# A transformer block on eight cores: the stage ahead of attention reordered, part of the output projection moved into attention, softmax sums broadcast before they are inverted

## The chip, the cores and the metric

The kernel runs on the 8 cores of one Trainium2 chip, one program on each core, with no exchange between the cores. The metric is the device time of the slowest core, in microseconds (us). One execution was profiled; its rows are those of core 4, the slowest one, where no other core is named.

## What is computed

One block of a streaming encoder over 1024 tokens of width 1024 (float32), and a final norm. The reference, cut to what matters:

```python
mod = (silu(c) @ w_ada + b_ada)                     # 1024 -> 6 x 1024
sh1, sc1, gt1, sh2, sc2, gt2 = split(mod, 6)
h = rmsnorm(x, g_mix) * (1 + sc1) + sh1
proj = h @ w_in                                     # q 256 | latent 128 | key rope 64 | pool 512
y_mla = mla_mixer(...)                              # 4 heads, chunk-causal softmax over the latents
y_pool = pool_mixer(...)                            # 4 groups, trailing means over 2, 4, 8, 16 tokens
x = x + gt1 * (concat([y_mla, y_pool]) @ w_o)
h = rmsnorm(x, g_ffn) * (1 + sc2) + sh2
x = x + gt2 * ((silu(h @ w_gate) * (h @ w_up)) @ w_down)   # d_ff 2816
return rmsnorm(x, g_final)
```

In `mla_mixer`, q and the latents get a norm of their own, the scores are `q_lat . c_kv + q_rope . k_rope`, the softmax weights multiply the latents, and `w_uv` lifts the result of each head to 128 columns.

## The kernel before

**Tiling.** Each core owns 128 tokens. It computes the latents and rope keys of all 1024 tokens (its own tile stands at place 1), and q, the pooled part, attention, output projection and FFN for its own 128. Every core reads all weights.

**The weight stream.** Big weights come in 59 pieces of 1 MB (`STREAM`) through a ring of 9 slots (`RING`). SyncE issues piece i as soon as piece i - 9 has been used (`piece`, L289 to L297). The order is: scale 1 (`SC1`, 4 pieces), shift 1 (`SH1`, 4), scale 2 (`SC2`, 4), gate 1 (`GT1`, 4), two pieces of `w_o`, shift 2 (`SH2`, 4), gate 2 (4), then 22 pieces of gate and up weights and 11 of down weights. The other half of `w_o` lies in a tile of its own, `WO`.

**Who reads the modulation.** TensorE multiplies `SC1`, `SH1` and gate 2. VectorE reads `SC2`, `GT1` and `SH2` itself: `mod_sums(n)` (L737) takes the next n of 24 half pieces, each 128x1024. Items 0 to 7 (`SC2`) and 16 to 23 (`SH2`) are products with the broadcast conditioning vector `CB` and a row sum (L756), items 8 to 15 (`GT1`) add a scaled tile to `SUMG` (L750). The program places the 24 items by hand between the steps of VectorE's queue, in the counts 2, 4, 1, 1, 2, 3, 3, 2, 6. Every second item frees a ring slot.

**The stage ahead of attention.** TensorE projects keys and latents (`project`, L991), forms token sums of squares, the shift columns, and the broadcast of the conditioning vector (`CDIAG`, L1022, which ScalarE copies to `CB`, L472). Then follow the q projection (L1031), the shift row (L1034), three of four pooled input groups (`pool_inputs`, L1044), transposes of x (L1053), q's transposes (L1057), the fourth pooled group, and q's projections (L1063, L1068). ScalarE takes the squares of q (L481) and of the eight latent tiles (L484); VectorE makes one joint inverse root for the eight latent tiles and q (`RSKQ`, L763 to L768) after `mod_sums(2)`, then scales the latents (L769). Tile `KRB` (L785) is the first of the low halves that the split matmuls of the scores read.

**Attention**, written out by hand per head on every engine. TensorE: `scores`, `turn` (transposes of the weights), `inverse_sums` (L1132), `values` (L1139), `up_values` (L1146). VectorE: `row_max`, `inverse_sum` (reciprocal of the 128 row sums and a diagonal matrix from it, L808 and L809), half of the copies of the turned weights, `latent_out` (L821). ScalarE: the exponential, the other copies, `sums_wide` (the broadcast of the inverted sums from PSUM to `RB`, L531), `head_out`.

**After attention.** TensorE multiplies by `w_o` in four pieces (L1187), two pooled ones first (`WO_ORDER`), with the gate row (`gate`, L961) after the third. The gate row needs `SUMG` complete, its high half from ScalarE (`GATEHI`, L563) and its low half from GpSimd (`GATELO`, L429); behind this GpSimd splits the final gain (L434, L435) and then the even FFN pieces (`RINGHI`, L439). VectorE finishes `mod_sums`, forms scale and shift 2 (L851 to L853), then the residual (`GATED` L860, `X` L861), norm, `XN` (L867). After the transposes the FFN runs (L1250, L1234, L1284), each product as three products of split halves.

## Time and profile before

| what | us |
|---|---|
| median of 3 runs (lowest, highest) | 260.37 (258.74, 260.52) |
| the profiled execution | 258.86 |
| its span, core 4 (the slowest) | 257.1 |
| its span, fastest core (core 2) | 253.1 |
| TensorE busy | 228.5 (89%) |
| VectorE busy | 207.9 (81%) |
| ScalarE busy | 86.0 (33%) |
| GpSimd busy | 103.6 (40%) |
| mean DMA rate | 290 GB/s |

The span is from the first to the last instruction; 1.8 us of the execution lie outside it. The execution that was profiled is 1.5 us below the median. Times within the span are given as us from its start. The shares of busy time are averages over stages of different kinds, so each stage has to be looked at by itself.

### The profile page before, as it was taken

The numbers are of one execution on the slowest core, as the hardware profiler recorded it, in microseconds if no ns is written. First come the engines' busy times: TensorE is split into PE (matmuls) and PEld (weight loads), VectorE is DVE, ScalarE is ACT, GpSimd is POOL, SyncE is SP. The second block draws the span as 40 slices with busy tenths as digits, with TensorE's granted clock in tenths as the row PEclk, the third lists the DMA queues.
The fourth block names the chain that finished last, engine by engine and source line by source line (L and its number), as shares of the span: only waits on it lengthen the run. The fifth ranks groups of instructions, "written<-read, shape, count | busy, mean of one in ns | idle before, by whom it ended". The sixth has DMA issues, their size and how long they took to land.

```text
span 257.1 us, 3120 instructions; the slowest of 8 cores (253.1 to 257.1 us)
## 1 busy us (share of the span) xinstructions
PE 228.5 (89%) x1120; PEld 178.8 (70%) x1120; DVE 207.9 (81%) x287; ACT 86.0 (33%) x161; POOL 103.6 (40%) x99
## 2 busy tenths in 40 slices
PE   6779999699589998799959999999999999999970
PEld 6558887369578777744424867788888888888850
DVE  0573776494999899999489999989999999999923
ACT  2024330044147442310219652333333334333011
POOL 4000000005906880046330964355556565555421
PEclk9799999769979999998876888888888888888886
DMA  5999999999999999999999999999999999980002
GB/s 124 302 323 343 345 334 348 334 334 356 335 343 322 306 325 345 330 356 331 327 308 256 364 277 263 363 263 356 335 310 367 330 321 354 309 265 10 0 1 82
DMA packets 17312, 74.52 MB, mean 290 GB/s; under 512 B 2312, under 2 KB 2440, under 8 KB 12816
## 3 DMA queue, kind: packets, MB, share of 16 engines
q1 hardware_dynamic: 17296, 74.31, 88.6%
q8 instruction: 9, 0.15, 0.2%
q14 instruction: 7, 0.06, 0.1%
HBM read 73.78 MB, written 0.52 MB: 289 GB/s over the span
## 4 chain that ended last, share of the span: by engine, by line
PE 57%; DMA 19%; DVE 15%; SPq 3%; ACT 2%; issue 2%; DVEq 0%
PE PS L1234 25%; PE PS L1284 13%; DMA XT<-in_x_t 10%; DMA RING<-in_stream 9%; PE PS L1187 6%; DVE SUMG L750 4%; PE PS L1250 3%; DVE RING L756 2%; DVE NEGM L800 1%; PE PS L1044 1%; PE PS L943 1%; PE PS L961 1%; PE PS L1259 1%; SPq L294 1%; DVE PT L813 1%
## 5 line engine op out<-in xcount | busy, mean ns | idle before, releaser
L874 DVE TENSOR_TENSOR RINGLO<-RING,RINGHI 128x1024 fp32r<-128x1024 f32 (+1 forms) x74 | 95.6, 1344 | 0.0
L439 POOL TENSOR_SCALAR RINGHI<-RING 128x1024 fp32r<-128x1024 f32 (+1 forms) x38 | 64.2, 1706 | 55.7 <-PE PS L1234 28.2
L573 ACT ACTIVATE RINGHI<-RING 128x1024 fp32r<-128x1024 f32 (+1 forms) x36 | 32.4, 960 | 11.2 <-PE PS L1284 11.2
L1234 PE MATMUL PS<-RINGLO,H2THI 128*128 128x512 f32 x80 | 35.9, 449 | 0.0
L1234 PE MATMUL PS<-RINGHI,H2THI 128*128 128x512 f32 x80 | 34.6, 433 | 0.0
L1234 PE MATMUL PS<-RINGHI,H2TLO 128*128 128x512 f32 x80 | 34.6, 433 | 0.0
L756 DVE SCALAR_TENSOR_TENSOR RING<-RING,CB 128x1024 f32<-128x1024 f32 x16 | 25.0, 1609 | 0.4 <-DMA RING<-in_stream 0.4
L991 PE MATMUL PS<-WKVS,XT 128*128 128x192 f32 x128 | 23.5, 336 | 1.1 <-DMA XT<-in_x_t 1.1
L991 PEld LDWEIGHTS PS<-WKVS,XT 128*128 128x128 f32 x128 | 21.4, 195 | 3.5 <-issue 2.3
L372 POOL MEMSET SUMG<- 128x1024 f32 x1 | 1.0, 959 | 52.8 <-PE PS L991 52.8
L1234 PEld LDWEIGHTS PS<-RINGLO,H2THI 128*128 128x128 f32 x80 | 17.5, 218 | 3.9 <-DVE RINGLO L874 0.4
L1234 PEld LDWEIGHTS PS<-RINGHI,H2TLO 128*128 128x128 f32 x80 | 17.4, 218 | 3.6
L1234 PEld LDWEIGHTS PS<-RINGHI,H2THI 128*128 128x128 f32 x80 | 17.5, 219 | 3.5 <-issue 0.3
L1284 PE MATMUL PS<-RINGLO,ATHI 128*128 128x512 f32 x44 | 19.2, 437 | 0.0
L1284 PE MATMUL PS<-RINGHI,ATLO 128*128 128x512 f32 x44 | 19.0, 433 | 0.0
L1284 PE MATMUL PS<-RINGHI,ATHI 128*128 128x512 f32 x44 | 19.0, 433 | 0.0
L593 ACT ACTIVATE SG<-PS 128x256 f32<-128x256 f32 x11 | 4.2, 383 | 43.3 <-PE PS L1234 41.8
L943 PE MATMUL PS<-RING,CREP 128*32 128x512 f32 x64 | 9.6, 726 | 1.7 <-DMA RING<-in_stream 1.7
L1284 PEld LDWEIGHTS PS<-RINGHI,ATLO 128*128 128x128 f32 x44 | 9.6, 218 | 2.0
L1284 PEld LDWEIGHTS PS<-RINGHI,ATHI 128*128 128x128 f32 x44 | 9.6, 218 | 1.9
L1284 PEld LDWEIGHTS PS<-RINGLO,ATHI 128*128 128x128 f32 x44 | 9.6, 218 | 1.9
L460 ACT ACTIVATE XSQ<-XT 128x2048 f32<-128x2048 f32 x4 | 7.6, 1910 | 9.1 <-DMA XT<-in_x_t 9.1
(236 smaller groups left out, 377.4 us busy)
## 6 DMA issues: line engine op xcount, KB each, us to landing
RING<-in_stream SPq DMA_DIRECT2D x58, 512.0 KB, 15.0
RING<-in_stream SPq DMA_DIRECT2D x26, 1024.0 KB, 22.9
XT<-in_x_t SPq DMA_DIRECT2D x4, 1024.0 KB, 19.7
RING<-in_stream SPq DMA_DIRECT2D x16, 256.0 KB, 10.6
WPI<-in_w_pin SPq DMA_DIRECT2D x2, 1024.0 KB, 18.4
WO<-in_w_o SPq DMA_DIRECT2D x2, 1024.0 KB, 15.2
WQ<-in_w_q SPq DMA_DIRECT2D x1, 1024.0 KB, 38.9
WKV<-in_w_kv SPq DMA_DIRECT2D x1, 768.0 KB, 8.3
```

The costliest lines, as they stand in the source:

```text
L439: make_hi(pool, n, lambda hi, raw: pool.tensor_scalar(hi, raw, 1.0, 0.0, ALU.mult, ALU.add).then_inc(S["w_pool"], 1))
L460: act.activation(XSQ[:, q % 2], XT[:, q], ACT.Square).then_inc(S["squared"], 1)
L573: make_hi(act, n, lambda hi, raw: act.activation(hi, raw, ACT.Copy).then_inc(S["w_act"], 1))
L750: then(dve.scalar_tensor_tensor(SUMG[:], tile, CS[:, k:k + 1], SUMG[:], ALU.mult, ALU.add))
L756: ins = dve.scalar_tensor_tensor(tile, tile, 1.0, CB[:], ALU.mult, ALU.mult, accum_out=CSUM[:, int(m == SH2), k:k + 1])
L874: dve.tensor_tensor(RINGLO[:, slot, cols], RING[:, slot, cols], RINGHI[:, n % HI_SLOTS, cols].bitcast(F32), ALU.subtract).then_inc(S["w_lo ...
L943: ins = pe.matmul(PS[32 * g:32 * g + 32, SUM_BANK[i], :], CREP[:, 2 * q + par, :], w[:, par, half(hf)], start=(q == 0), stop=(q == 3), til ...
L991: ins = pe.matmul(PS[:, t // 2, (t % 2) * KV:(t % 2 + 1) * KV], XT[:, q, a, tok(t)], WKVS[:, 2 * q + a], start=(q == 0 and a == 0 and t % ...
L1187: ins = pe.matmul(PS[:, hf, :], Y[:, 2 * q + a], w[:, a, half(hf)], start=(z == 0 and a == 0), stop=(z == 3 and a == 1))
L1234: ins = pe.matmul(PS[:, GU_BANK[j % 3], :], H2T[a][:, 4 * kh + k], w[b][:, k], start=(kh == 0 and k == 0 and z == 0), stop=(kh == 1 and k ...
L1250: ins = pe.matmul(PS[:, GU_BANK[0], :], H2T[a][:, 4 * kh + k], w[b][:, k], start=(kh == 0 and k == 0 and z == 0), stop=(kh == 1 and k == 3 ...
L1284: ins = pe.matmul(PS[:, hf, :], AT[x_][:, f], w[y_][:, b % 4], start=(f == 0 and z == 0), stop=(f == FT - 1 and z == 2))
```

## The change

It has these parts:

1. `CDIAG` is formed first on VectorE, its broadcast matmuls stand where ten idle matmuls (`keep_busy(10)`) stood on TensorE, and ScalarE copies `CB` early. `project(3, ...)` runs to its end ahead of the shift sums. The transposes of x stand ahead of the q projection.
2. The inverse root is split: q's alone (128x1) ahead of the shift copy; that of the latents after their squares. ScalarE now scales and transposes q first and squares the latents behind it. `mod_sums(2)` ahead of the root and `mod_sums(4)` behind it are gone. The reduction to `SHPART` becomes three adds.
3. `pool_inputs(2)` moves behind q's transposes, `pool_inputs(3)` behind q's projections.
4. In attention ScalarE makes the diagonal from the sums themselves, TensorE broadcasts it (`sum_rows`), and VectorE takes the reciprocal of the 128x128 result in PSUM (`latent_out`). `inverse_sum` and `sums_wide` are gone, and `values` no longer waits for `RB`.
5. `mix_out(0)` and `mix_out(1)`, the pooled pieces of `w_o`, stand inside attention, behind `sum_rows(3)` and behind `values(3)`.
6. The 24 items of `mod_sums` are placed in the counts 3, 1, 2, 2, 2, 1, 13.

The diff, cut to its core:

```diff
--- before.py
+++ after.py
+            if q == 1:
+                act.wait_ge(S["cb_done"], 1)
+                for hf in range(2):
+                    act.activation(CB[:, half(hf)], PS[:, CB_BANK[hf], :], ACT.Copy).then_inc(S["cb_ready"], 1)
...
-        act.wait_ge(*used("ada", 4 * SH1 + 3))
-        act.wait_ge(S["sc_sel"], 4)
-        act.activation(EV[:], PS[:, SUM_BANK[0], :], ACT.Copy).then_inc(S["ev_ready"], 1)
-
-        act.wait_ge(S["cb_done"], 1)
-        for hf in range(2):
-            act.activation(CB[:, half(hf)], PS[:, CB_BANK[hf], :], ACT.Copy).then_inc(S["cb_ready"], 1)
-
         act.wait_ge(S["rs_ready"], 1)
         for t in range(NT):
             act.wait_ge(S["k_done"], t // 2 + 1)
             act.activation(TMO[:, t], PS[:, t // 2, (t % 2) * KV:(t % 2 + 1) * KV], ACT.Copy, scale=NEWT[:, 2, t:t + 1]).then_inc(S["k_out"], 1)
 
+        act.wait_ge(*used("ada", 4 * SH1 + 3))
+        act.wait_ge(S["sc_sel"], 4)
+        act.activation(EV[:], PS[:, SUM_BANK[0], :], ACT.Copy).then_inc(S["ev_ready"], 1)
...
         act.wait_ge(S["q_done"], 1)
-        act.activation(JUNK[:], PS[:, 4, 0:QR], ACT.Square, accum_out=SSKQ[:, NT:]).then_inc(S["kvq_ss"], 1)
-        act.wait_ge(S["latents_ready"], 1)
-        for t in range(NT):
-            act.activation(CKV[:, t], TMO[:, t, 0:LAT], ACT.Square, accum_out=SSKQ[:, t:t + 1]).then_inc(S["kvq_ss"], 1)
-        act.wait_ge(S["rskq_ready"], 1)
+        act.activation(JUNK[:], PS[:, 4, 0:QR], ACT.Square, accum_out=SSKQ[:, NT:]).then_inc(S["q_ss"], 1)
+        act.wait_ge(S["rsq_ready"], 1)
         act.activation(CQ[:], PS[:, 4, 0:QR], ACT.Copy, scale=RSKQ[:, NT:]).then_inc(S["cq_ready"], 1)
         act.wait_ge(S["cq_T"], 1)
         for r in range(2):
             ins = act.activation(CQT[:, r], PS[:, 5, r * P:(r + 1) * P], ACT.Copy, scale=CC[:, C_GQ + r:C_GQ + r + 1])
         ins.then_inc(S["cqt_ready"], 1)
+        act.wait_ge(S["latents_ready"], 1)
+        for t in range(NT):
+            act.activation(CKV[:, t], TMO[:, t, 0:LAT], ACT.Square, accum_out=SSKQ[:, t:t + 1]).then_inc(S["kv_ss"], 1)
...
+            if h >= 2:
+                act.wait_ge(S["rb_done"], h - 1)
+            act.wait_ge(S["exp_done"], h + 1)
+            act.activation(DIAG[:, h % 2], IDENT[:], ACT.Copy, scale=SUM[:, h:h + 1]).then_inc(S["diag_ready"], 1)
...
-        def sums_wide(h):
-            act.wait_ge(S["rb_done"], h + 1)
-            if h >= 2:
-                act.wait_ge(S["ol_ready"], h - 1)
-            act.activation(RB[:, h % 2], PS[:, HEAD_BANK[h % 2], 2 * P:3 * P], ACT.Copy).then_inc(S["rb_out"], 1)
...
+        dve.wait_ge(S["act_silu"], 1)
+        dve.wait_ge(S["pool_const"], 1)
+        dve.tensor_tensor(CDIAG[:], across(IDENT[:], KT, P), over(CS[:], KT, P), ALU.mult).then_inc(S["cdiag_ready"], 1)
...
-        dve.tensor_reduce(SHPART[:], SHP[:].rearrange("p k n -> p n k"), AX.X, ALU.add).then_inc(S["shp_ready"], 1)
+        then(dve.tensor_tensor(SHP[:, 0:4], SHP[:, 0:4], SHP[:, 4:8], ALU.add))
+        then(dve.tensor_tensor(SHP[:, 0:2], SHP[:, 0:2], SHP[:, 2:4], ALU.add))
+        dve.tensor_tensor(SHPART[:], SHP[:, 0], SHP[:, 1], ALU.add).then_inc(S["shp_ready"], 1)
+
+        dve.wait_ge(S["q_ss"], 1)
+        then(dve.tensor_scalar(NV[:, 0, NT:], SSKQ[:, NT:], 1.0 / QR, EPS, ALU.mult, ALU.add))
+        inverse_root(RSKQ[:, NT:], (NV[:, 0, NT:], NV[:, 1, NT:]))
+        dve.sem_inc(S["rsq_ready"], 1)
...
-        mod_sums(2)
-
-        dve.wait_ge(S["kvq_ss"], NT + 1)
-        dve.tensor_scalar(NV[:, 0, 0:NT], SSKQ[:, 0:NT], 1.0 / LAT, EPS, ALU.mult, ALU.add)
-        then(dve.tensor_scalar(NV[:, 0, NT:], SSKQ[:, NT:], 1.0 / QR, EPS, ALU.mult, ALU.add))
-        inverse_root(RSKQ[:], (NV[:, 0], NV[:, 1]))
-        dve.sem_inc(S["rskq_ready"], 1)
+        dve.wait_ge(S["kv_ss"], NT)
+        then(dve.tensor_scalar(NV[:, 0, 0:NT], SSKQ[:, 0:NT], 1.0 / LAT, EPS, ALU.mult, ALU.add))
+        inverse_root(RSKQ[:, 0:NT], (NV[:, 0, 0:NT], NV[:, 1, 0:NT]))
+        dve.sem_inc(S["rskv_ready"], 1)
+        dve.wait_ge(S["rskv_ready"], 1)
         dve.tensor_tensor(CKV[:], TMO[:, :, 0:LAT], over(RSKQ[:, 0:NT], NT, LAT), ALU.mult).then_inc(S["kv_ready"], 1)
-        mod_sums(4)
-
 
         dve.wait_ge(S["qr_done"], 1)
...
-        mod_sums(1)
+        mod_sums(3)
...
-        def inverse_sum(h):
-
-            dve.wait_ge(S["exp_done"], h + 1)
-            if h >= 2:
-                dve.wait_ge(S["rb_done"], h - 1)
-            then(dve.reciprocal(RSUM[:, h:h + 1], SUM[:, h:h + 1]))
-            dve.tensor_scalar(DIAG[:, h % 2], IDENT[:], RSUM[:, h:h + 1], None, ALU.mult).then_inc(S["diag_ready"], 1)
...
-            dve.wait_ge(S["rb_out"], h + 1)
+            dve.wait_ge(S["rb_done"], h + 1)
+            then(dve.reciprocal(RB[:, h % 2], PS[:, HEAD_BANK[h % 2], 2 * P:3 * P]))
...
         mod_sums(1)
         row_max(0)
         row_max(1)
-        inverse_sum(0)
         turned(0)
         mod_sums(2)
         row_max(2)
-        inverse_sum(1)
         latent_out(0)
         turned(1)
-        mod_sums(3)
+        mod_sums(2)
         row_max(3)
-        inverse_sum(2)
         latent_out(1)
         turned(2)
-        inverse_sum(3)
-        mod_sums(3)
+        mod_sums(2)
         latent_out(2)
         turned(3)
-        mod_sums(2)
+        mod_sums(1)
         latent_out(3)
 
-        mod_sums(6)
+        mod_sums(13)
...
-        keep_busy(10)
+        pe.wait_ge(S["cdiag_ready"], 1)
+        for hf in range(2):
+            ins = pe.matmul(PS[:, CB_BANK[hf], :], ONES[:], CDIAG[:, 4 * hf:4 * hf + 4], start=True, stop=True)
+        ins.then_inc(S["cb_done"], 1)
         for q in range(3):
             project(q, range(0, 3))
+            if q == 1:
+                pe.wait_ge(S["cb_ready"], 2)
...
-        project(3, range(3, 5))
+        project(3, range(3, NT))
         for q in range(4):
             sums(0, q)
         shift_columns()
-        pe.wait_ge(S["cdiag_ready"], 1)
-        for hf in range(2):
-            ins = pe.matmul(PS[:, CB_BANK[hf], :], ONES[:], CDIAG[:, 4 * hf:4 * hf + 4], start=True, stop=True)
-        ins.then_inc(S["cb_done"], 1)
-        project(3, range(5, NT))
+
+        pe.wait_ge(S["k_out"], NT)
+        for k in range(KT):
+            ins = pe.transpose(PS[:, k // 4, tok(k % 4)], XT[:, k // 2, k % 2, tok(1)], IDENT[:])
+        ins.then_inc(S["x_T"], 1)
...
-        for g in range(3):
+        for g in range(2):
             pool_inputs(g)
 
-        for k in range(KT):
-            ins = pe.transpose(PS[:, k // 4, tok(k % 4)], XT[:, k // 2, k % 2, tok(1)], IDENT[:])
-        ins.then_inc(S["x_T"], 1)
         pe.wait_ge(S["cq_ready"], 1)
         for r in range(2):
             ins = pe.transpose(PS[:, 5, tok(r)], CQ[:, tok(r)], IDENT[:])
         ins.then_inc(S["cq_T"], 1)
-        pool_inputs(3)
+        pool_inputs(2)
...
+        pool_inputs(3)
...
-            pe.wait_ge(S["rb_out"], h + 1)
...
-        pe.wait_ge(S["py_ready"], 1)
-        for z, q in enumerate(WO_ORDER):
+        def mix_out(z):
+
+            q = WO_ORDER[z]
+            if z == 0:
+                pe.wait_ge(S["py_ready"], 1)
...
+        sum_rows(3)
+        mix_out(0)
+        up_values(2)
+        values(3)
+        mix_out(1)
+        up_values(3)
+        mix_out(2)
+        gate(0, 0)
+        gate(0, 1)
+        mix_out(3)
```

**VectorE, from the fourth head's sums to the end of the modulation sums, before.** `RING,CSUM` and `SUMG` are items of `mod_sums`, `OL` is `latent_out`, `PT` the turned weights.

```order
L808 RECIPROCAL RSUM<-SUM 128x1
L809 TENSOR_SCALAR DIAG<-IDENT,RSUM 128x128
L750 SCALAR_TENSOR_TENSOR SUMG<-RING,CS,SUMG 128x1024 x3
L821 SCALAR_TENSOR_TENSOR OL<-PS,CC,RB 128x128
L813 COPY PT<-PS 128x512
L756 SCALAR_TENSOR_TENSOR RING,CSUM<-RING,CB 128x1024 x2
L821 SCALAR_TENSOR_TENSOR OL<-PS,CC,RB 128x128
L756 SCALAR_TENSOR_TENSOR RING,CSUM<-RING,CB 128x1024 x6
```

The same place after the change, from the items ahead of the third `OL`:

```order
L750 SCALAR_TENSOR_TENSOR SUMG<-RING,CS,SUMG 128x1024 x2
L807 RECIPROCAL RB<-PS 128x128
L810 SCALAR_TENSOR_TENSOR OL<-PS,CC,RB 128x128
L801 COPY PT<-PS 128x512
L750 SCALAR_TENSOR_TENSOR SUMG<-RING,CS,SUMG 128x1024
L807 RECIPROCAL RB<-PS 128x128
L810 SCALAR_TENSOR_TENSOR OL<-PS,CC,RB 128x128
L750 SCALAR_TENSOR_TENSOR SUMG<-RING,CS,SUMG 128x1024 x5
L756 SCALAR_TENSOR_TENSOR RING,CSUM<-RING,CB 128x1024 x8
```

Behind the last `OL` stood 6 items, now there are 13; ahead of it, in these rows, stood 5 and now 3 stand there.

**TensorE, from the values of the third head to the third piece of the output projection, before.** `RING,Y` are the pooled pieces of `w_o`, `PT,CKV` the values, `OL,WUV` is `up_values`.

```order
L1139 MATMUL PS<-PT,CKV 128x128 x8
L1123 MATMUL PS<-IDENT,PR 128x128 x8
L1132 MATMUL PS<-DIAG,ONES 128x128
L1146 MATMUL PS<-OL,WUV 128x128
L1139 MATMUL PS<-PT,CKV 128x128 x8
L1146 MATMUL PS<-OL,WUV 128x128
L1187 MATMUL PS<-RING,Y 128x512 x8
L1187 MATMUL PS<-WO,Y 128x512 x4
```

After the change:

```order
L1122 MATMUL PS<-PT,CKV 128x128 x8
L1107 MATMUL PS<-IDENT,PR 128x128 x8
L1116 MATMUL PS<-DIAG,ONES 128x128
L1150 MATMUL PS<-RING,Y 128x512 x4
L1129 MATMUL PS<-OL,WUV 128x128
L1122 MATMUL PS<-PT,CKV 128x128 x8
L1150 MATMUL PS<-RING,Y 128x512 x4
L1129 MATMUL PS<-OL,WUV 128x128
L1150 MATMUL PS<-WO,Y 128x512 x4
```

One pooled piece stands ahead of the last values, one behind them; the third piece follows directly.

**ScalarE, ahead of attention, before.** `JUNK` is the square of q, `CKV,SSKQ` the squares of the latents, `CQT` the transposed q, `U` the pooled inputs.

```order
L481 ACTIVATE JUNK,SSKQ<-PS 128x256
L484 ACTIVATE CKV,SSKQ<-TMO 128x128 x8
L486 ACTIVATE CQ<-PS,RSKQ 128x256
L489 ACTIVATE CQT<-PS,CC 128x128 x2
L493 ACTIVATE U<-PS 128x288 x2
```

After the change:

```order
L481 ACTIVATE JUNK,SSKQ<-PS 128x256
L483 ACTIVATE CQ<-PS,RSKQ 128x256
L486 ACTIVATE CQT<-PS,CC 128x128 x2
L490 ACTIVATE CKV,SSKQ<-TMO 128x128 x8
L494 ACTIVATE U<-PS 128x288
```

The eight squares moved from ahead of `CQ` to behind `CQT`, which waits for TensorE's transposes.

## Rows read from the trace of the kernel before

**Rows 1.** The chain of work that ended last, core 4: start us, us, what

```profile
107.95 2.29 DVE RING L756 x4
...
111.05 11.79 PE PS L1187 x24
...
138.11 6.52 PE PS L1250 x24
...
217.29 31.52 PE PS L1284 x120
```

**Rows 2.** Stretches, core 4: us, busy PE, PEld, DVE, ACT, POOL, PEclk, DMA share, GB/s

```profile
120.00:130.00 10.00, 10.00 (x34) 4.00 (x32) 6.21 (x11) 2.27 (x5) 2.33 (x3) 0.81 1.00 311
...
230.00:240.00 10.00, 10.00 (x40) 8.31 (x39) 10.00 (x13) 2.19 (x4) 7.39 (x8) 0.81 0.07 24
```

**Rows 3.** Timeline of core 4 ahead of attention: start us, us, engine, line [idle before]

```profile
60.85 6.04 PE L1044 MATMUL PS<-HT,WPI 128*128 128x144 f32 x48
...
61.05 0.36 DVE L732 COPY SHIFT<-PS 128x192 f32<-128x192 f32 x1 [3.75 <-PE PS L1034]
...
62.71 0.31 ACT L484 ACTIVATE CKV<-TMO 128x128 f32<-128x128 f32 x1 [1.50 <-DVE TMO L735]
...
66.48 0.69 DVE L765 TENSOR_SCALAR NV<-SSKQ 128x8 f32<-128x8 f32 x1
...
71.45 0.47 ACT L486 ACTIVATE CQ<-PS,RSKQ 128x256 f32<-128x256 f32 x1 [6.30 <-DVEq L768]
...
79.84 1.28 DVE L785 TENSOR_TENSOR KRB<-PS,KRA 64x512 fp32r<-64x512 f32 x2
```

**Rows 4.** The instructions on tile WPI, core 4

```profile
L319 SPq DMA_DIRECT2D WPI<-in_w_pin x1: 507/507/507, 39.7 to 39.7; - x1
...
DMA to landing us min/median/max: 16.8/18.4/19.9
```

**Rows 5.** Timeline of core 4 in attention

```profile
94.14 0.15 DVE L808 RECIPROCAL RSUM<-SUM 128x1 f32<-128x1 f32 x1
...
101.08 0.28 DVE L809 TENSOR_SCALAR DIAG<-IDENT,RSUM 128x128 f32<-128x128 f32 x1
...
102.63 4.03 DVE L750 SCALAR_TENSOR_TENSOR SUMG<-RING,CS,SUMG 128x1024 f32<-128x1024 f32 x3
...
107.41 0.49 PE L1146 MATMUL PS<-OL,WUV 128*128 128x128 f32 x2 [1.30 <-DVE OL L821]
```

**Rows 6.** Timeline of core 4 from the last latents to the residual

```profile
110.16 0.35 DVE L821 SCALAR_TENSOR_TENSOR OL<-PS,CC,RB 128x128 f32<-128x128 f32 x1
...
112.46 2.53 POOL L429 TENSOR_TENSOR GATELO<-SUMG,GATEHI 128x1024 fp32r<-128x1024 f32 x1 [15.54 <-ACT GATEHI L563]
...
112.71 3.36 DVE L756 SCALAR_TENSOR_TENSOR RING<-RING,CB 128x1024 f32<-128x1024 f32 x1
...
116.00 2.04 DVE L756 SCALAR_TENSOR_TENSOR RING<-RING,CB 128x1024 f32<-128x1024 f32 x1
...
117.97 3.35 DVE L756 SCALAR_TENSOR_TENSOR RING<-RING,CB 128x1024 f32<-128x1024 f32 x1
...
125.29 2.23 POOL L439 TENSOR_SCALAR RINGHI<-RING 128x1024 fp32r<-128x1024 f32 x2 [5.05 <-DMA RING<-in_stream]
...
126.08 0.69 DVE L860 TENSOR_TENSOR GATED<-PS,GT 128x512 f32<-128x512 f32 x1 [3.13 <-PE PS L1187]
...
128.86 0.69 DVE L861 TENSOR_TENSOR X<-X,GATED 128x512 f32<-128x512 f32 x1
```

**Rows 7.** Stretches of core 0, columns as in rows 2

```profile
60.00:110.00 50.00, 45.27 (x269) 41.47 (x268) 44.81 (x75) 20.56 (x56) 23.39 (x36) 0.79 0.99 335
...
224.00:245.00 21.00, 21.00 (x94) 17.39 (x93) 21.00 (x22) 5.84 (x10) 11.73 (x11) 1.00 0.38 126
```

**Rows 8.** Timeline of core 0, VectorE after attention

```profile
111.95 0.35 DVE L821 SCALAR_TENSOR_TENSOR OL<-PS,CC,RB 128x128 f32<-128x128 f32 x1 [0.25 <-PE PS L1139]
...
128.76 0.69 DVE L860 TENSOR_TENSOR GATED<-PS,GT 128x512 f32<-128x512 f32 x1 [4.00 <-PE PS L1187]
```

64 lines of the change are left out of this document (23 added, 41 removed).

## The prediction

> **What bounds the kernel now.** I read the chain that ended last, then the stretches, then the timeline where the chain changes engine. In the chain [rows 1] the reader is to see one long unbroken part: from 138.1 us TensorE does the FFN to the end of the down projection (217.3 + 31.5 = 248.8), and 8.3 us of norm and output follow. In that part TensorE is busy 10.0 of each 10 us at a granted clock of 0.81 [rows 2], and VectorE, as full, keeps up. So the FFN takes what it takes, and a change ahead of it is worth what it moves the FFN's start. What sets that start is seen in the timeline [rows 6]: the residual (`GATED`) begins at 126.08, after VectorE waited 3.13 us for TensorE's output projection, and ends at 128.86 + 0.69 = 129.55; norm, transposes and H2 fill the 8.5 us to 138.1. VectorE had finished its 24 items of `mod_sums` just before: its slack is 3.1 us, and no more. Ahead of that VectorE is the engine that is hardly ever idle (6.21 of 10 us busy even in the stretch with that wait [rows 2]). The change adds work behind the last head on exactly this engine, so I follow VectorE, with TensorE beside it.
>
> **Stage ahead of attention.** Before: `SHIFT` at 61.05; the joint root starts at 66.48, after two items, and takes 5.0 us to 71.45 (its small steps alternate with GpSimd's rope work); `KRB` starts at 79.84 [rows 3]. After: `SHIFT` can come about 0.8 us sooner (60.3: the `CDIAG` matmuls and 0.9 us of the reduction leave the path, q's own root of about 1.8 us enters). Then VectorE waits for the eight squares, and these now stand behind `CQT`, thus behind TensorE's transposes of q, behind `pool_inputs(0)` and `(1)`, behind the second half of WPI. That was issued at 39.7 and took 19.9 us [rows 4], so it is there at 59.6 to 60.1. The 24 matmul passes left of those two groups take 24 x 6.04 / 48 = 3.0 us [rows 3], the transposes and `CQT` 1.0, the squares 8 x 0.31 = 2.5 [rows 3]: 66.5. VectorE is idle from 61.8 to there, 4.7 us in which before it did two items. The root of the latents then costs between 2 us (without GpSimd beside it) and the 5.0 measured; GpSimd's rope is nearly through, so 2.7: 69.2. Scaling the latents 1.2, q's rope 1.3, three items at 2.29 / 2 = 1.15 [rows 1] 3.4, and about 0.9 of GpSimd's copies between them: `KRB` at **76.0**, bounds 75 to 77.5. It is 3.8 us sooner than 79.84; the q path alone would have allowed more, but the three items stand in front.
>
> **Attention.** Before, 110.16 - 79.84 = 30.3 us lie between `KRB` and the last `OL` [rows 3, 6]. Four edits count on the chain. `mix_out(0)` now stands ahead of `values(3)`: a third of 11.79 us is 3.9 us at mixed clock, 3.4 at full clock [rows 1]; I take 3.4. It covers the 1.30 us in which TensorE waited for `OL` [rows 5]. The wait of `values(0)` for `RB` goes: 0.5. The diagonal on ScalarE costs VectorE nothing and stands 0.3 us on ScalarE behind each exponential, on the chain once or twice: 0.3. The reciprocal of 128x128 from PSUM is not in the trace; its nearest rows are `DIAG` with the same shape at 0.28, and `RECIPROCAL` of one column at 0.15 [rows 5]. I take 0.3 each; on the chain for the last head 0.3. Sum 30.3 + 3.4 - 1.3 - 0.5 + 0.3 + 0.3 = 32.5, less 0.3 since fewer items stand ahead of the row maxima: 32.2, bounds 30.5 to 34.5. The last `OL` then starts at 76.0 + 32.2 = **108.2**, 2.0 us sooner. In that time VectorE is idle again, some 4 us before the last `OL`, while TensorE does `mix_out(0)` and `values(3)`: only one item stands there.
>
> **Behind attention.** Before, 6 items stood behind the last `OL`; now 13: five of `SUMG` at 4.03 / 3 = 1.34 [rows 5] and eight at 1.15, together 6.7 + 9.2 = 15.9 us. GpSimd's `GATELO` and its two gain splits start when `SUMG` is done and fall among these items as they did before, where three items took 3.36, 2.04 and 3.35 [rows 6] instead of 1.15: + 5.3. `OL` itself, scale and shift: 0.8. So VectorE is free at 108.2 + 15.9 + 5.3 + 0.8 = 130.2. GpSimd's first `RINGHI` copies, at 125.29 before because the piece landed then [rows 6], now also fall among items: between 0 and 2 us, I take 0.4. **130.6** against 126.08. TensorE is no longer what comes last: third piece, gate row (waiting for `GATELO` until about 119) and fourth piece are over by 124.5; its 7 us saved by the two pieces inside attention are spent waiting. The residual takes 2.9 us instead of 3.5, as its second half waits for nothing: end at 133.5 against 129.55, **+ 4.0 us**.
>
> **From there to the end** nothing changes: the same 8.5 us, the same FFN. TensorE is idle for about 10 us before it instead of 3, which can cost it some half-clock matmuls, 0 to 1 us; I take 0. Ring slots of items 11 and up are freed up to 10 us later, so DMA may run dry for 1 to 2 us near 109; the first FFN pieces land 1 us later while TensorE wants them 4 us later, so this is hidden. Moving `CDIAG` early is free: TensorE had idle matmuls there and waits for x from DMA.
>
> **Sum.** 258.86 + 4.0 = 262.9 for an execution like the profiled one. That one lies 1.5 us under the median of 260.37; against the median 260.4 + 4.0 = **264.4 us**.
>
> **Cores at the lower clock.** Core 0 had 0.79 from 60 to 110, where core 4 had 1.0, and full clock from 224 [rows 2, 7]. There the last `OL` came at 111.95 and the residual at 128.76 [rows 8]. By the same steps: `KRB` 76.6, then 32.2 us to `OL` + 4.2 for the piece at 0.81 - 1.2 = 35.2, so 111.8; + 22 + up to 2 of `RINGHI` = 134 to 136 against 128.8, that is + 4.5 to + 6. As core 0 ended 0.7 us before core 4, it would end the run at + 4 to + 5.3. This keeps the sum from being too high.
>
> **Rivals.**
> *The last wait stays TensorE's (faster).* For it: the q path itself is some 7 us sooner, and the two pieces cover TensorE's waits. It needs VectorE's tail to be 5 us shorter than I have it, say the idle times at 61.8 and before the last `OL` absent and the GpSimd ops beside idle. Then the residual starts 15.9 us behind the last `OL` as now, at 121 to 124: -2 to -5, about 257 us. Against it: 13 items alone take 15.9 us.
> *A draw.* `KRB` at 74 and 31 us of attention: last `OL` at 105, residual free at 127.4, end at 130.3, + 0.8: 261.2. Here decides how late the squares are.
> *The clock comes back.* Core 0 had full clock from 224 on, core 4 was still at 0.81 from 230 to 240 [rows 2, 7]. If every core had it back from 224, the 28.8 us that the down projection would still need there at 0.81 would shrink by 19%: -5.5 on + 4.0, 258.9 us, a draw too. For it: the move of dense matmuls shifts what the clock sees in each core. Against it: core 4 did not get it, and it was the slowest.
> *The reciprocal is slow (slower still).* If its 127 further elements cost eight times those of `DIAG` ((0.28 - 0.15) x 8 = 1.04), one takes 1.2 us instead of 0.3, on the chain in two or three of four heads: + 2 to 3, 267 us. Of this the Trainium skill, page VectorE: DVE Perf Modes, section First, the fixed hardware budget, says that `Reciprocal` is an iterative divide with a repeat count of 8; no run here shows whether that is eight times the time or a longer pipe.
> *DMA starves* by over 6 us where the slots come late: the FFN would wait for pieces, + 2 beyond the sum, 266.4 us. Against it: TensorE starts 4 us later.
>
> **Chances.** The forecast 0.47, still slower (reciprocal, low clock, DMA) 0.16, draw 0.13, clock back 0.10, faster 0.14. About 0.05 of the forecast's own spread (its bounds give + 1.5 to + 7) lies under + 1%. A measurement of this kernel can tell about 1%, 2.6 us. Slower by over 1%: 0.42 + 0.16 = 0.58; within 1%: 0.13 + 0.10 + 0.05 = 0.28; faster 0.14. The range leaves out most of the fast case and the far end of the slow: 258.2 to 268.6; the forecast's own is 262 to 267.
>
> **What would show it.** Right: `mod_sums` ends near 130 with the residual directly behind it, and not behind TensorE; VectorE idle about 4.7 us before the latents' root and 4 us before the last `OL`; TensorE idle some 10 us ahead of `XN`'s transposes; FFN start near 142. Wrong: the residual still waiting for TensorE, `KRB` before 74, or an FFN that takes another time than 110.7 us (the clock).

## The result, and the profile after

The changed kernel takes 269.22 us (median of 4 runs, 267.58 to 270.77) against 259.56 us before (4 runs, 257.43 to 260.52): a ratio of 1.038, 95% interval 1.032 to 1.045, or 9.7 us more. The forecast was 4.0 us more, 264.4, in a range up to 268.6: the direction is right, the size is not, and the time lies outside the range. Where a ratio has an interval it leaves out slow executions (one die over 1% longer than the other at a lower clock, or over 1.5% above the fastest of the kernel), while the medians are of all executions.

The slowest core is now core 0. From the page of the changed kernel come the span and the busy tenths in 40 slices of 6.7 us:

```profile
span 269.0 us, 3088 instructions; the slowest of 8 cores (262.5 to 269.0 us)
...
PE   6879999799839999993915999999999999999970
...
PEclk9999999869876888887775788888888888888885
...
GB/s 158 311 335 333 348 342 337 343 336 352 339 341 312 328 334 268 101 156 295 272 323 298 347 270 340 344 317 323 316 332 334 325 334 339 292 218 9 2 0 78
```

The reader is to see: TensorE's trough of "3915" (slices 19 to 22), which is the wait for VectorE that the forecast named; the DMA trough of 101 and 156 GB/s (slices 17 and 18), which is longer than the 1 to 2 us that it named; and a granted clock that shows no 9 behind slice 10. The 3 in slice 12 of TensorE is a fourth, a wait ahead of attention that the forecast did not have.

The stage ahead of attention, timeline of core 4 (start us, us, engine, line), answers to [rows 3]:

```profile
61.63 0.36 DVE L732 COPY SHIFT<-PS 128x192 f32<-128x192 f32 x1
...
66.95 0.31 DVE L763 TENSOR_SCALAR NV<-SSKQ 128x8 f32<-128x8 f32 x1 [3.71 <-ACT CKV L490]
...
71.24 1.23 DVE L767 TENSOR_TENSOR CKV<-TMO,RSKQ 128x1024 f32<-128x1024 f32 x1
...
76.44 1.62 DVE L756 SCALAR_TENSOR_TENSOR RING<-RING,CB 128x1024 f32<-128x1024 f32 x1
...
77.99 1.27 DVE L781 TENSOR_TENSOR KRB<-PS,KRA 64x512 fp32r<-64x512 f32 x2
```

VectorE waits for the squares, as forecast (3.71 us and not 4.7, since `SHIFT` comes at 61.63 and not at 60.3), but its root takes 71.24 - 66.95 = 4.3 us and not 2.7, and `KRB` comes at 78.0, 1.9 us sooner than 79.84 and not 3.8. TensorE's scores behind it, same core:

```profile
76.26 0.47 PE L1087 MATMUL PS<-CKVTHI,QLHI 128*128 128x512 f32 x1 [0.47 <-ACT CKVTHI L515]
80.64 0.80 PE L1090 MATMUL PS<-CKVTHI,QLLO 128*128 128x512 f32 x1 [3.90 <-DVE QRA L786]
...
82.08 0.63 PE L1098 MATMUL PS<-CKVTLO,QLHI 128*128 128x512 f32 x1
82.51 0.63 PE L1087 MATMUL PS<-CKVTHI,QLHI 128*128 128x512 f32 x1
...
84.32 0.39 PE L1087 MATMUL PS<-CKVTHI,QLHI 128*128 128x512 f32 x1
84.55 0.39 PE L1090 MATMUL PS<-CKVTHI,QLLO 128*128 128x512 f32 x1
```

TensorE has run ahead and waits 3.90 us for VectorE. Then its matmuls start 0.43 us apart (82.08 to 82.51), where those at full clock start 0.23 apart (84.32 to 84.55). The granted clock of core 4 is 0.99 from 76.0 to 80.6 us and 0.55 from 80.6 to 84.3. In core 4 the 7 matmuls behind the wait go at that pace, in core 0 12 of them. All eight cores have it: a wait of 2.8 to 4.3 us at this place, and 7 to 12 matmuls at half clock behind it. Before, no core had either.

In attention and behind it, VectorE of core 4, answers to [rows 5, 6]:

```profile
103.60 0.96 DVE L807 RECIPROCAL RB<-PS 128x128 f32<-128x128 f32 x1 [0.21 <-PE PS L1122]
...
110.13 0.96 DVE L807 RECIPROCAL RB<-PS 128x128 f32<-128x128 f32 x1 [3.40 <-issue]
111.13 0.35 DVE L810 SCALAR_TENSOR_TENSOR OL<-PS,CC,RB 128x128 f32<-128x128 f32 x1
111.39 6.78 DVE L750 SCALAR_TENSOR_TENSOR SUMG<-RING,CS,SUMG 128x1024 f32<-128x1024 f32 x5
...
120.72 3.35 DVE L756 SCALAR_TENSOR_TENSOR RING<-RING,CB 128x1024 f32<-128x1024 f32 x1
...
124.01 2.04 DVE L756 SCALAR_TENSOR_TENSOR RING<-RING,CB 128x1024 f32<-128x1024 f32 x1
...
125.98 3.35 DVE L756 SCALAR_TENSOR_TENSOR RING<-RING,CB 128x1024 f32<-128x1024 f32 x1
...
132.81 0.87 DVE L836 TENSOR_TENSOR SH2C<-CSUM,CC 128x8 f32<-128x8 f32 x1
...
133.80 0.90 DVE L838 SCALAR_TENSOR_TENSOR G<-G,CC 128x8 f32<-128x8 f32 x1
134.62 0.68 DVE L845 TENSOR_TENSOR GATED<-PS,GT 128x512 f32<-128x512 f32 x1
```

The reciprocal takes 0.96 us (0.3 was taken), and VectorE is idle for 3.40 us ahead of the last one (some 4 us forecast). The tail is the forecast's almost to the line: five items of `SUMG` in 6.78, the three slowed items of 3.35, 2.04 and 3.35, and the residual directly behind the sums, with no wait for TensorE (before: 3.13 us of it [rows 6]). TensorE of core 4 in the same stretch:

```profile
123.10 0.79 PE L946 MATMUL PS<-GATEHI,ONESR 128*128 128x512 f32 x1 [5.96 <-POOLq L430]
...
142.07 1.97 PE L1190 MATMUL PS<-IDENT,XN 128*128 128x128 f32 x8 [9.99 <-DVE XN L852]
...
146.49 1.19 PE L1238 MATMUL PS<-RINGHI,H2THI 128*128 128x512 f32 x4
```

It waits 5.96 us for the gate row's low half and 9.99 us for `XN`, so both waits of the forecast are there. And the last stretch, cores 4 and 0 (columns as in [rows 2]):

```profile
230.00:240.00 10.00, 10.00 (x40) 8.31 (x39) 10.00 (x9) 2.76 (x5) 5.63 (x5) 0.81 0.66 224
```

```profile
224.00:245.00 21.00, 21.00 (x83) 17.43 (x83) 20.57 (x19) 7.38 (x12) 13.22 (x10) 0.81 0.79 234
```

Core 0 had the full clock here before (1.00 [rows 7]) and now has 0.81, like all eight.

The time by sections, read from the timelines: starts in us; FFN start is its first matmul, FFN end the start of the last `GATED`, which waits for the down projection:

| | `KRB` | last `OL` | first `GATED` | FFN start | FFN end |
|---|---|---|---|---|---|
| before, core 4 | 79.84 | 110.16 | 126.08 | 138.04 | 248.84 |
| forecast, core 4 | 76.0 | 108.2 | 130.6 | 142.0 | 252.8 |
| after, core 4 | 77.99 | 111.13 | 134.62 | 146.49 | 256.91 |
| before, core 0 | 79.74 | 111.95 | 128.76 | 141.17 | 247.93 |
| after, core 0 | 77.17 | 114.46 | 137.95 | 149.48 | 260.51 |
| before, mean of 8 | 79.3 | 110.6 | 126.9 | 138.3 | 247.2 |
| after, mean of 8 | 76.9 | 111.1 | 134.7 | 146.4 | 257.0 |

In the mean 8.1 of the 9.8 us are there when the FFN starts; 1.6 come in the FFN: before, four cores (0, 1, 6 and 7) took 107 us for it and four 111, after all eight take 110 to 111. Part of the 2.4 us by which `KRB` is sooner in the mean is that three items of `mod_sums` stand ahead of it and not six.

### The profile page after: what moved, and what is told of

It reads as the page before. It is cut to its first block, busy times and chain, and to the rows that moved or that the text cites. A ratio compares the mean times of both kernels' runs of the same rounds, so it can differ in the third digit from the quotient of the medians.

```text
span 269.0 us, 3088 instructions; the slowest of 8 cores (262.5 to 269.0 us)
## 1 busy us (share of the span) xinstructions
PE 235.5 (88%) x1100; PEld 184.4 (69%) x1100; DVE 208.7 (78%) x293; ACT 86.7 (32%) x161; POOL 99.6 (37%) x99
## 4 chain that ended last, share of the span: by engine, by line
PE 69%; DVE 18%; DMA 5%; issue 4%; ACT 2%; SPq 1%; DVEq 0%
PE PS L1222 24%; PE PS L1272 13%; PE PS L976 7%; DVE RING L756 7%; DMA RING<-in_stream 5%; PE PS L928 3%; PE PS L1020 3%; PE PS L1238 3%; PE PS L1122 2%; DVE SUMG L750 2%; PE PS L1029 1%; PE PS L954 1%; PE PS L1090 1%; DVE RB L807 1%; PE PS L1247 1%
## 5 line engine op out<-in xcount | busy, mean ns | idle before, releaser
L859 DVE TENSOR_TENSOR RINGLO<-RING,RINGHI 128x1024 fp32r<-128x1024 f32 (+1 forms) x74 | 93.9, 1322 | 0.2 <-ACT RINGHI L567 0.2
L439 POOL TENSOR_SCALAR RINGHI<-RING 128x1024 fp32r<-128x1024 f32 (+1 forms) x38 | 62.8, 1671 | 57.4 <-PE PS L1222 31.0
L567 ACT ACTIVATE RINGHI<-RING 128x1024 fp32r<-128x1024 f32 (+1 forms) x36 | 32.4, 961 | 11.2 <-PE PS L1272 11.2
L976 PE MATMUL PS<-WKVS,XT 128*128 128x192 f32 x128 | 22.8, 331 | 0.4 <-DMA XT<-in_x_t 0.4
L976 PEld LDWEIGHTS PS<-WKVS,XT 128*128 128x128 f32 x128 | 20.6, 190 | 2.4 <-issue 1.2
L429 POOL TENSOR_TENSOR GATELO<-SUMG,GATEHI 128x1024 fp32r<-128x1024 f32 x1 | 3.4, 3422 | 34.4 <-ACT GATEHI L557 34.4
L750 DVE SCALAR_TENSOR_TENSOR SUMG<-RING,CS,SUMG 128x1024 f32<-128x1024 f32 x8 | 10.2, 1281 | 0.4
```

The costliest lines, as they stand in the source:

```text
L439: make_hi(pool, n, lambda hi, raw: pool.tensor_scalar(hi, raw, 1.0, 0.0, ALU.mult, ALU.add).then_inc(S["w_pool"], 1))
L567: make_hi(act, n, lambda hi, raw: act.activation(hi, raw, ACT.Copy).then_inc(S["w_act"], 1))
L750: then(dve.scalar_tensor_tensor(SUMG[:], tile, CS[:, k:k + 1], SUMG[:], ALU.mult, ALU.add))
L859: dve.tensor_tensor(RINGLO[:, slot, cols], RING[:, slot, cols], RINGHI[:, n % HI_SLOTS, cols].bitcast(F32), ALU.subtract).then_inc(S["w_lo ...
L976: ins = pe.matmul(PS[:, t // 2, (t % 2) * KV:(t % 2 + 1) * KV], XT[:, q, a, tok(t)], WKVS[:, 2 * q + a], start=(q == 0 and a == 0 and t % ...
```

## How the runs are compared

In one execution some cores run with the full clock and some at 0.81 for long stretches, and which do varies from run to run and between the three chips used. So beside medians I compare cores of like clock: the median span of all cores, of all executions of a kernel, whose mean granted clock is at least 0.84 and below 0.86, and of those at 0.94 and above (number of cores in brackets). The clock a core gets is itself partly the kernel's work, so this says what a kernel costs at a given clock and not how often it gets it.

| kernel | span at 0.84 to below 0.86 | at 0.94 and above |
|---|---|---|
| before, beside e2 to e5 | 256.9 (46) | 249.2 (4) |
| before, beside g and h | 255.6 (33), 256.4 (28) | 249.6 (34), 249.3 (29) |
| before, beside e6 and f | 252.5 (1) | 249.7 (7) |
| g0 before again | 256.1 (13) | 249.4 (16) |
| after | 264.1 (15), h0 264.2 (6) | h0 256.8 (4) |
| e2 both holes | 258.2 (18) | 252.9 (2) |
| e3 copy for reciprocal | 262.1 (20) | |
| e4 pieces back | 261.6 (24) | |
| e5 before, 13 behind | 259.9 (7) | |
| e6 gain early | 259.6 (20) | |
| f1, g1 stage only | 259.3 (19), 257.9 (12) | f1 255.7 (1), g1 252.5 (33) |
| f2 stage and sums | 259.5 (17) | |
| f3 stage, gain early | 258.5 (23) | |
| g2 before, pieces in, gain early | 254.8 (13) | 250.0 (23) |
| g3 before, gain early | 257.0 (12) | 250.2 (12) |
| h1 stage kept busy | 257.6 (4) | 250.0 (22) |
| h2 after kept busy | 264.0 (19) | 256.4 (14) |
| h3 g2, gate early, 4 and 4 | 255.2 (22) | 249.7 (17) |

At like clock the change costs 7 to 8.5 us at either level (264.1 and 264.2 against 255.6 to 256.9, 256.8 against 249.3); the rest of the 9.7 I put down to the clock of the slowest core; no run holds that clock fixed. Where e2 to e6 are compared with the changed kernel, the numbers are those of its first four runs, as it did not run beside them again. On the chip of e6 and f hardly a core of before stands in the first range (24 of 56 had 0.86 to 0.88, at 252.1), so those rows compare with each other only. Of e5 only 7 of 32 cores stand in the first range; its row says little by itself (see there).

## The experiments

**Which part costs what** (one chip, before 260.47 us there). e2 moves items from the tail to where VectorE waits:

```diff
+        mod_sums(2)
         dve.wait_ge(S["kv_ss"], NT)
...
-        mod_sums(1)
+        mod_sums(5)
         latent_out(3)
 
-        mod_sums(13)
+        mod_sums(7)
```

> The changed kernel with only the places of the 24 items moved: two into VectorE's idle time ahead of the latents' root, five instead of one ahead of the last OL, seven instead of 13 behind it. Theory A (what stands on VectorE behind the last OL sets the FFN's start): OL stays within 1 us, scale and shift are done about 14 to 15 us behind it instead of 21.7, TensorE becomes the last wait, and the time falls by 5 to 8 us, to 261 to 264. Theory B (the loss is in the stage itself, by the slower reciprocals, the pieces inside attention and the clock): the time falls by less than 2 us. Theory C (ring slots freed late leave DMA without work near 110 us, and the FFN waits for its pieces): the hole in the DMA rate shrinks with the earlier items; the fall is as in A, but the FFN's first matmuls now follow the landing of pieces, not H2.

263.13 us, ratio 1.011 (1.008 to 1.015). First `GATED` at 128.3 in the mean of the cores, where the changed kernel has 134.7: 6.4 us are the place of six items, and at like clock the span is 5.9 us shorter. Theory A had the time right, but two of its steps wrong: the last `OL` came 2 us later, at 113.1, and VectorE still ends last in all eight cores, none of whose residuals waits for TensorE.

e3 puts a copy where the reciprocal stands, so the inversion of the softmax sums is left out:

```diff
-            then(dve.reciprocal(RB[:, h % 2], PS[:, HEAD_BANK[h % 2], 2 * P:3 * P]))
+            then(dve.tensor_copy(RB[:, h % 2], PS[:, HEAD_BANK[h % 2], 2 * P:3 * P]))
```

> The changed kernel with a copy in place of the reciprocal of the 128x128 sums in PSUM: the inversion is left out, all else stands. Theory B part: a copy of 128x128 takes about 0.28 instead of 0.96 us; if the reciprocals lie on the chain of three or four heads the last OL comes 2 to 2.7 us sooner and the time falls by 2 to 2.7 us. If TensorE covers them in all but the last head, 0.7 us and within noise.

266.5 us, ratio 1.023 (1.009 to 1.036). The copy of core 4:

```profile
107.56 0.29 DVE L807 COPY RB<-PS 128x128 f32<-128x128 f32 x1 [3.84 <-issue]
107.88 0.35 DVE L810 SCALAR_TENSOR_TENSOR OL<-PS,CC,RB 128x128 f32<-128x128 f32 x1
```

0.29 us where the reciprocal takes 0.96. From `KRB` to the last `OL` it takes 32.6 us in the mean of the cores, against 34.2 in the changed kernel (33.5 in h0 below): 0.9 to 1.6 of the 2.7 us that four reciprocals add are on the chain. At like clock the span is 2.0 us shorter.

e4 puts `mix_out(0)` and `mix_out(1)` behind `up_values(3)` again:

```diff
-        mix_out(0)
         up_values(2)
         values(3)
-        mix_out(1)
         up_values(3)
+        mix_out(0)
+        mix_out(1)
         mix_out(2)
```

> The changed kernel with mix_out(0) and mix_out(1) behind up_values(3) again. Theory A with VectorE last: the last OL comes 3 to 4 us sooner (one piece fewer ahead of values(3)), the 13 items still end last, the time falls by 2.5 to 3.5 us to 266. Theory that TensorE's work behind attention is last: no gain or a loss of 1 to 3 us, since 7 to 8 us of matmuls come back behind attention.

264.74 us, ratio 1.017 (1.011 to 1.023), 2.5 us shorter than the changed kernel at like clock; from `KRB` to the last `OL` 31.1 us in the mean. With 13 items behind it VectorE ends last, and whatever delays the last `OL` delays the end, so here the pieces cost what they put in front of it.

e5 is the kernel before with only the tail of the changed one: counts 2, 4, 1, 1, 2, 1, 0, 0, 13.

```diff
-        mod_sums(3)
+        mod_sums(1)
         row_max(3)
...
-        mod_sums(3)
         latent_out(2)
         turned(3)
-        mod_sums(2)
         latent_out(3)
 
-        mod_sums(6)
+        mod_sums(13)
```

> The kernel before with one change: items of mod_sums placed 2, 4, 1, 1, 2, 1, 0, 0, 13 instead of 2, 4, 1, 1, 2, 3, 3, 2, 6. Theory A: last OL up to 2 us sooner, seven items of 1.15 to 1.34 us more behind it, 3 to 4 us of VectorE's slack used up first: 3 to 5 us slower than before, 263 to 265. Theory B: within 1 us of before, since attention itself is as it was. Theory C: slower by 1 to 2 us with a hole in the DMA rate and FFN stalls.

267.33 us, ratio 1.023 (1.015 to 1.032): more than the 263 to 265 of theory A. VectorE of core 4:

```profile
111.29 0.35 DVE L821 SCALAR_TENSOR_TENSOR OL<-PS,CC,RB 128x128 f32<-128x128 f32 x1 [2.54 <-PE PS L1137]
111.56 6.77 DVE L750 SCALAR_TENSOR_TENSOR SUMG<-RING,CS,SUMG 128x1024 f32<-128x1024 f32 x5
...
132.98 0.92 DVE L849 TENSOR_TENSOR SH2C<-CSUM,CC 128x8 f32<-128x8 f32 x1
```

132.98 - 111.29 = 21.7 us from the last `OL` to `SH2C`, to a tenth the 21.7 of the changed kernel (132.81 - 111.13), in a kernel with nothing else of the change. The FFN starts at 144.7 in the mean of the cores, against 138.3 before and 146.4 in the changed kernel. What the tail costs at like clock is known only roughly, as most cores of e5 had a lower clock: 3.0 us at 0.84 to below 0.86 (7 cores), 5.4 at 0.83 to 0.84 (262.6 of 15 cores against 257.2 of 17). With the 5.9 us of e2 it is the largest single part that these runs show; the parts overlap and don't add up.

**GpSimd's gain split.** e6, f3 and g3 move it ahead of its wait for the gate row, so that it no longer runs beside VectorE's items:

```diff
+        pool.wait_ge(S["gfin_in"], 16)
+        pool.wait_ge(S["s_done"], HEADS)
...
         pool.wait_ge(S["gate_hi"], 1)
```

> The changed kernel with GpSimd's split of the final gain (1.0 and 2.1 us of holding VectorE up) ahead of its wait for GATEHI. Theory A: these two ops leave the 13 items, the stretch from OL to scale and shift falls from 21.7 to 18.5 us, the time by 2.5 to 3.5 us to 266. Rival: GpSimd's FFN copies move up into the gap and hold VectorE up instead, or the split now holds up attention: less than 1 us.

262.2 us. From the last `OL` to `SH2C` 18.7 us and not 21.7: 3.0 us of the changed kernel's tail are the price of items beside the gain split. What that is worth in time is not shown, as the changed kernel did not run beside it (before took 254.43 us there).

> The stage alone together with the early split of the gain. Behind the last OL 6 items then take 9.3 instead of 12.4 us, but TensorE's output projection, 15.9 us behind OL, ends last already: same as the stage alone within 1 us, unless the split holds up attention by its 3 us. Theory A says no gain; were VectorE's tail still the bound, 3 us faster.

261.68 us. With 6 items behind, `OL` to `SH2C` falls from 12.4 to 9.4, and TensorE ends last again; 0.8 us shorter than f1 at like clock, within the 1 us forecast.

> The kernel before with only GpSimd's gain split moved ahead of its wait. Theory: VectorE becomes free 2 us sooner, but it had 3.1 us of slack against TensorE, which still ends last: ratio 1.00 within 0.3%. Rival: it slows an operation of VectorE in attention and costs 0.5 to 1 us.

259.47 us, and in the kernel before it brings nothing, as it had slack there (257.0 against 255.6, 250.2 against 249.6: a loss of 0.6 to 1.4, which the rival had). The traces show where: with the split inside attention the last `OL` comes 1.1 us later behind `KRB` (32.4 us in the mean against 31.3 in g0 and before), and likewise in f3 (34.2 against 33.1 in f1).

**The stage by itself.** f1 and g1 are one kernel on two chips: the stage of the changed kernel; attention, sums, pieces and a tail of 6 items as before.

> Parts 1 to 3 of the change alone: the new stage ahead of attention, with attention, inverted sums and the two pieces as before, and the 24 items placed 3 (ahead of the latents' root), 3, 1, 2, 3, 3, 3, 6. Theory A: KRB some 2.4 us sooner than before on the mean core (77), last OL near 108, 12.4 us to scale and shift, TensorE the last wait again: 1.5 to 3 us faster than before, ratio 0.988 to 0.995. Rival: the stage itself costs time (squares late, pooled groups late): ratio 1.00 or above.

262.01 us on a chip where before took 254.43: a loss, where I had looked for a gain. Part of it is the clock: at the lower level most cores of f1 had 0.84 to 0.86, those of before 0.86 to 0.88. Why that is so on this chip stays open. Where both have cores, at 0.90 to 0.93, f1 spans 253.0 us (14 cores) and before 250.1 (17): a loss of 2.9 us.

> As the run of the stage alone, but with the new form of the softmax sums (diagonal on ScalarE, reciprocal of 128x128 on VectorE). The items are placed the same way. Each head costs VectorE 0.97 instead of 0.15 + 0.28 us: 0.5 us more. If VectorE has no slack in attention, last OL 1.5 to 2 us later and the time 1.5 to 2 us longer than the stage alone; if TensorE and ScalarE gain what VectorE loses, within 0.5 us of it.

264.69 us; the new sums on top of the stage. From `KRB` to the last `OL` 35.0 us and not 33.1, but the first `GATED` only 0.7 us later (130.0 against 129.3), and at like clock the spans are within 0.2 us: with the short tail most of the reciprocal is hidden.

g0 and g1 give both traces from one chip.

> The kernel before, unchanged, so that its trace comes from the same chip as the three others. Expected: ratio 1.00 within 1%. Stage by stage (mean over the cores) `KRB` about 79.3, last `OL` about 110.5, first `GATED` about 127, FFN start about 138. On the clock two theories: (A) the full clock at the end, which 4 of 8 cores of before had in the 20 us ahead of the FFN's end and none of after, is a matter of the chip and its moment: here another number of cores has it, also none; (B) it belongs to the kernel: again 3 or more cores have it, and their FFN takes about 107 us and not 110.7.

> Only the stage ahead of attention is that of the changed kernel; attention's sums, the pieces behind attention and 6 items behind the last head are as before. My theory, from the steps of the prediction: the stage by itself brings the FFN's start forward or leaves it (ratio 0.985 to 1.005), and the loss of the whole change comes from the 13 items behind the last head, the pieces and the reciprocal. Rival, as an earlier run on another chip hints (there it was some 3% slower, without a trace of before beside it): the stage loses, by one of two ways that this trace tells apart: (R1) on the critical path, then `KRB` is not sooner than the copy of before's on this chip and the FFN starts 2 to 4 us later; (R2) by the clock, then the FFN starts within 1 us of the copy's but takes 2 us or more longer at a lower granted clock. Ratio 1.01 to 1.03 with either.

g0: 259.07 us; g1: 259.45. The medians hardly differ, but at full clock the spans are 252.5 against 249.6, a loss of 3 us. The two traces must be read by clock: all eight cores of g1 had 0.94 to 0.96, of g0 only cores 2 to 5, the others 0.85 to 0.86. The mean of all cores has `KRB` 0.8 us sooner and the last `OL` 1.1 later; against the four like cores `KRB` is only 0.2 us sooner (77.9 against 78.1), the last `OL` 2.7 later (111.2 against 108.5) and the FFN's start 3.6 later (138.0 against 134.4), while the FFN takes the same 106 us. So (R2) is out, and (R1) holds: with six items ahead of `KRB`, as before, the new order brings it forward by next to nothing. But 2.9 of the 3.6 us arise between `KRB` and the last `OL`, which (R1) did not name; the stage ahead of `KRB` by itself loses nothing. The FFN of g0 takes 105 to 107 us in all eight cores, which fits both (A) and (B); h0 below decides between them. Core 4 of g0, then of g1:

```profile
70.60 3.54 PE L1044 MATMUL PS<-HT,WPI 128*128 128x144 f32 x16
...
80.47 0.47 PE L1103 MATMUL PS<-CKVTHI,QLHI 128*128 128x512 f32 x1 [0.52 <-ACT CKVTHI L515]
...
81.88 0.39 PE L1103 MATMUL PS<-CKVTHI,QLHI 128*128 128x512 f32 x1
82.11 0.40 PE L1106 MATMUL PS<-CKVTHI,QLLO 128*128 128x512 f32 x1
```

```profile
66.72 2.13 PE L1047 MATMUL PS<-HT,WPI 128*128 128x144 f32 x16
...
74.52 0.63 PE L1084 MATMUL PS<-IDENT,QRN 128*64 128x128 f32 x4 [3.50 <-DVE QRN L783]
...
80.87 0.79 PE L1108 MATMUL PS<-CKVTHI,QLLO 128*128 128x512 f32 x1 [3.28 <-DVE QRA L793]
...
82.74 0.63 PE L1105 MATMUL PS<-CKVTHI,QLHI 128*128 128x512 f32 x1
83.17 0.63 PE L1108 MATMUL PS<-CKVTHI,QLLO 128*128 128x512 f32 x1
```

Before, TensorE too ran at half clock for a while, behind a wait of 4.91 us, but over `pool_inputs(3)` (3.54 us at a granted clock of 0.59, where the same 16 take 2.13 at 1.00 in g1), and it came to the scores at full clock, with a wait of 0.52 us. In the new order `pool_inputs(3)` lies earlier, TensorE then waits 3.50 and 3.28 us, and the half clock falls on the scores, which everything waits for. To test it, idle matmuls were put into both waits, nothing else changed:

```diff
+        keep_busy(8)
         pe.wait_ge(S["qrn_ready"], 1)
...
                 if h == 0 and i == 0:
+                    keep_busy(14, 1)
                     pe.wait_ge(S["score_lo"], 4)
```

> g1_stage_again with idle matmuls on TensorE: 8 ahead of the transposes of `QRN`, 14 behind the first matmul of the scores, where it waited 3.5 and 3.3 us for VectorE. Nothing else is changed. Theory (half clock): all 20 matmuls of the first two heads' scores now run at 0.23 us and not 0.43, the last `OL` comes 2 us sooner after `KRB` (31 us and not 33.3), and cores at equal clock are 1.5 to 2.5 us shorter than g1's (250.5 and not 252.7 at the full clock). Rival (order): the scores are late because VectorE forms `QLLO`, `QRA` and `CKVTLO` late; the idle matmuls change nothing or cost up to 1 us.

Core 4 of h1:

```profile
76.37 3.29 PE L986 MATMUL PS<-ONES 128*128 128x128 f32 x28
80.47 0.50 PE L1110 MATMUL PS<-CKVTHI,QLLO 128*128 128x512 f32 x1 [0.81 <-DVE QRA L793]
...
81.59 0.40 PE L1106 MATMUL PS<-CKVTHI,QLHI 128*128 128x512 f32 x1
81.82 0.40 PE L1110 MATMUL PS<-CKVTHI,QLLO 128*128 128x512 f32 x1
```

And the stretch from 74 to 88 us of core 4, in g0, g1 and h1 (us, busy PE, granted clock, DMA share, GB/s):

```profile
74.00:88.00 14.00, 13.05 (x83) 1.00 1.01 328
```

```profile
74.00:88.00 14.00, 9.93 (x34) 0.63 1.01 332
```

```profile
74.00:88.00 14.00, 12.30 (x78) 1.00 0.99 316
```

The clock is back in all eight cores, matmuls start 0.23 us apart, from `KRB` to the last `OL` it takes 31.5 us and not 33.2 in core 4, and at full clock the span is 250.0 against 252.5 (250.5 was expected). The half-clock theory holds there. In attention it accounts for 1.8 of the 2.9 us (cores at 0.94 and above: 30.4 in g0, 33.3 in g1, 31.5 in h1); where the other 1.1 us arise stays open. The median is 261.86 us (258.05 to 267.29), no better than g1's, as the slowest core of each execution is one at the lower clock. At 0.84 to 0.86 the gain isn't seen (257.6 of only 4 cores, against 257.9); that stays open.

> The changed kernel, unchanged, for a trace and times from the same chip as the three others. Theory: cores at a mean granted clock of 0.84 to 0.88 span 263 to 264 us as in its first runs, cores at 0.94 to 0.97 (of which its first runs had none) 257 to 258, that is again 8 us more than before at the same clock. Rival: its loss depends on the chip, the difference at equal clock is under 5 us.

> The changed kernel with the same 8 and 14 idle matmuls. Theory (half clock): last `OL` 1.5 to 2.5 us sooner than in h0_after_again, and the FFN's start with it, as the tail behind it stays 21.7 us to the end of the sums; ratio to before 1.027 to 1.03 where the changed kernel has 1.038. Rival: no change within 0.5 us.

h0: 266.7 us; h2: 266.81 (259.49 to 267.07); before 258.51 beside them. In h0 the theory holds: 264.2 and 256.8 us at the two levels, 7.5 to 7.8 more than before. Its FFN takes 104 to 105 us in six cores and 110.8 in cores 2 and 3, so the changed kernel too gets the full clock there, and of g0's two theories (A) holds. In h2 no score runs at half clock any more. Last `OL` 1.5 us sooner (108.0 against 109.5 in the mean), but the FFN's start only 1.2 us and the span at like clock 0.2 to 0.4: the lower end of what was expected for `OL`, and for the whole what the rival had. Where the rest of the 1.5 us went was not followed up.

**A version that keeps the good part.** g2 is the kernel before with the two pieces inside attention and the gain split early; h3 also has ScalarE's `GATEHI` ahead of `head_out(3)`, and 4 items ahead of the last `OL` and 4 behind it (2 and 6 in g2).

```diff
+        mix_out(0)
         up_values(2)
         values(3)
+        mix_out(1)
         up_values(3)
+        mix_out(2)
```

> The kernel before with two things from what was learnt: the two pooled pieces inside attention as in the changed kernel, and GpSimd's split of the final gain ahead of its wait for the gate. Items, sums and stage are as before. Theory: of the four edits the pieces are the good one, as TensorE's wait is what ends last before; VectorE then ends last, and the gain split no longer slows its items by some 2 us. Last `OL` 2.1 us later (3.4 for the piece less 1.3 that it covers), VectorE free at last `OL` + 0.4 + 6.9 + 2.2 + 0.8, first `GATED` at +12 to +12.5 after the last `OL` and not +15.9, so the FFN starts 1.5 to 2.5 us sooner: ratio 0.990 to 0.994. Rival: TensorE behind the last head still needs 13 us (third piece, gate row waiting for its low half, fourth piece), or the last head comes 4 us later: ratio 1.00 to 1.01.

> g2_before_pieces_in_gain_early with two more edits: ScalarE copies the gate row's high half ahead of the last head's copy (it stood behind it, at 117.3, with `SUMG` done at 107), and two of the six items behind the last `OL` stand ahead of it, where VectorE waited 2.69 us. Theory: the gate row no longer waits (1.31 us), VectorE is free at last `OL` + 8; TensorE ends last, at 113.3 + 3.45 x 3 + 0.2 + 1.0 = 124.9, and the first `GATED` comes at 123.3 and not 124.85: 1.5 us shorter than g2 at equal clock, 2.5 shorter than before at the lower clock; ratio to before 0.985 to 0.992. Rival: the freed slots come later or the two items delay the last `OL` (they meet GpSimd's low half), and nothing is gained over g2.

g2: 256.32 us where before took 258.68; h3: 258.17 where before took 258.51. The cores are at different clocks in most of these executions, so no interval is given. At the lower clock g2 is 0.8 us shorter than the before beside it (254.8 against 255.6), h3 1.2 (255.2 against 256.4); at full clock both are 0.4 longer. In g2 the residual comes 11.5 us behind the last `OL`, better than the 12 to 12.5 expected, but the last `OL` comes 34.5 us behind `KRB` and not 31.3: 3.2 us later where 2.1 were expected, and 1.1 of it is what the early gain split costs in g3. The pieces without the early split were not run. Core 4 of g2, then of h3:

```profile
121.84 0.50 PE L961 MATMUL PS<-GATEHI,ONESR 128*128 128x512 f32 x1 [1.31 <-POOLq L436]
```

```profile
119.59 0.80 PE L961 MATMUL PS<-GATEHI,ONESR 128*128 128x512 f32 x1
...
133.94 1.19 PE L1256 MATMUL PS<-RINGHI,H2THI 128*128 128x512 f32 x4
```

The gate row's wait is gone in h3 and its first `GATED` comes at 122.89 and not 124.85 as expected, but the FFN starts at 133.94 against 134.50, since the transposes and sums ahead of it now take 4.5 us and not 3.5 (133.94 - 129.44, 134.50 - 131.03), part of it at half clock (granted 0.50 from 130 to 132 us and 0.75 from 132 to 134, where g2 has 1.00). Whether g2 or h3 beats before is not shown.

## Why the prediction was wrong

Its path was right: VectorE's tail behind the last `OL` ends last. What failed are terms of its sum: the latents' root (2.7 us taken, 4.3 measured), the reciprocal (0.3 taken, 0.96 measured), the small operations beside GpSimd's copies (0.4 taken, 1.5 measured), and two terms that it put at nothing: half clock over the scores, and the full clock that core 0 has in the FFN and could lose. By its own steps, for core 4:

- **What bounds it, and that VectorE becomes last: right.** Residual directly behind the sums, TensorE idle 9.99 us, no longer waited for.
- **`KRB` at 76.0: missed by 2.0 us, outside its bounds of 75 to 77.5.** The squares came at 66.95, 0.45 later than forecast. Mis-sized is the latents' root: 4.3 us where 2.7 was taken, 1.6 more, as its small steps still run beside GpSimd's rope work (to 68.7 us) and the copies behind that. Behind the root all is as summed, 6.75 us against 6.8; one of the three items took 1.62 and not 1.15, which the 0.9 for GpSimd's copies covers.
- **Attention, 32.2 us: 33.1 in core 4, inside its bounds; 34.2 in the mean of the cores, against 31.3 before.** Two terms: the reciprocal, priced at 0.3 from `DIAG`, takes 0.96 (0.9 to 1.6 us of chain in e3); and the scores at half clock, which the forecast had nowhere: it looked for half clock only ahead of the FFN. Taking the half clock away brings the last `OL` 1.5 us sooner in the changed kernel, but its span at like clock only 0.2 to 0.4 (h2), so it is a small part of the 9.7. Seen from the rivals, "the reciprocal is slow" was the one that came true, at 0.96 and not 1.2 us; its + 2 to 3 were 2.0 us in e3 at like clock, which alone does not make the 9.7. That a step ahead of the scores became "some 7 us sooner" was read as harmless; it was a new wait, with a warm-up behind it.
- **Behind attention, 22.4 us: 23.5.** Right but for 1.1 us: `SH2C` and `G` take 0.87 and 0.90 us beside GpSimd's first `RINGHI` copies, for which 0.4 was taken and 0 to 2 allowed. e5 shows the rest by itself.
- **From the residual to the FFN, the same 8.5 us: 9.1** (146.49 - 136.66 - 0.69). 0 was taken of 0 to 1.
- **The same FFN: right for core 4** (110.4 against 110.8 us), in which the DMA trough is hidden although it spans two slices of 6.7 us and not 1 to 2 us. That it costs nothing is read from the FFN's time; no run takes the trough away by itself.
- **The slowest core: wrong.** Core 0 was given + 4 to + 5.3. From `KRB` to the last `OL` it takes 37.3 us where 35.2 were given; its 12 matmuls at half clock alone are an estimated 12 x (0.43 - 0.26) = 2.0 us, from the distance of their starts and of those behind them. Its FFN starts 8.3 us later and takes 111.0 us and not 106.8, since the full clock that it had from 224 on [rows 7] doesn't return. The rival "the clock comes back" was about gaining this; that it could be lost was not weighed. That rival also has a slip: behind 224 the down projection had 248.8 - 224 = 24.8 us left and not 28.8, so 19% are 4.7 us, and the rival's time 259.6.

The sum for core 4: 4.0 + 2.0 (`KRB`) + 0.9 (attention) + 1.1 (tail) + 0.6 (to the FFN) - 0.5 (residual and FFN) = 8.1, as measured. The remaining 1.6 us of the 9.7 I put down to the slowest core's clock, as the FFN is 1.6 us longer in the mean of the cores. That the change makes the full clock rarer is not shown: none of the 32 cores of its first four runs had a mean above 0.88, but neither had any of the eight in the profile before, and on another chip 20 of the 32 cores of h0 had it, beside 34 of the 80 of before.

Of the reciprocal the Trainium skill, page VectorE: DVE Perf Modes, section First, the fixed hardware budget, says that it is an iterative divide with a repeat count of 8. The traces show (0.96 - 0.15) / 127 = 6.4 ns for each further element, where the copy of e3, with the 0.15 of `RECIPROCAL` of one column [rows 5] taken for its start, gives (0.29 - 0.15) / 127 = 1.1 ns: nearly six times, not eight, and far from the once on which the sum rested.

## What to carry to other kernels

An operation that the trace has only at one column must be priced by a row of its own kind, or its slow bound must go into the sum, when it is on the chain four times. When a stage is reordered so that TensorE gets ahead of another engine, ask where its warm-up falls: work that nobody waits for is best left directly ahead of work that everyone does. And count what stands behind the last dependent step on the engine that feeds the next stage; holes ahead of it are worth filling first, as e2 shows with 5.9 us. Two traces are to be compared by cores of like clock, as a mean over cores can hide that a step brings nothing (`KRB` in g1).

## What the runs showed of the hardware

- After waits of 2.8 to 4.3 us in the changed kernel TensorE ran at half clock (1.2 of 2.4 GHz): 7 to 12 matmuls of 128x512 started 0.43 us apart, and not 0.23 or, in cores at 0.81, 0.26. Idle matmuls in the wait kept the clock in all eight cores (h1, h2).
- The lower clock goes by pairs of cores (0 and 1, 2 and 3, and so on). In all executions of e2 to h3 and of before beside them the mean clocks of a pair differ by at most 0.03, those of the two pairs of a die by up to 0.12. The cores of one die in g0, and the stretch from 60 to 110 us of its cores 0 and 2 (columns us, busy PE, granted clock, DMA share, GB/s):

```profile
core 0: 255.8 us, clock 0.858
core 1: 255.7 us, clock 0.849
core 2: 249.7 us, clock 0.958
core 3: 246.8 us, clock 0.970
```

```profile
60.00:110.00 50.00, 45.31 (x268) 0.79 0.98 329
...
60.00:110.00 50.00, 41.70 (x284) 0.97 0.99 334
```

The other pair of the same die is 6 to 9 us shorter, in the same program and execution. Of this the Trainium skill, page TensorE: Matmul & The Clock Gate, section Seeing it yourself, says that the peak-current limiter takes a whole die to 13/16; here one pair of a die had the lower clock for these 50 us and the other had not, and the measurement decides.
- A few tiny VectorE operations (128x8) took 0.87 to 0.92 us beside a GpSimd operation on large tiles, and 0.15 to 0.17 without. A GpSimd operation on a single partition does the same: in the changed kernel an item of 128x1024 took 3.35 us beside the subtraction of the gain split (1x1024, 3.19 us), and 1.21 in e6, where the split lies elsewhere.
